# Reordering the first block's recurrent and attention stages: masks, score products, low parts and exponentials in another order

### Which function is being tuned?

```python
n = _rmsnorm(h, pre_mix_norm[l])
proj = jnp.einsum('btd,dn->btn', n, w_in[l])
(gq, gk, gv, gz, gb, ga, aq, ak, av, iq, ik, iw, gate_a, gate_b) = jnp.split(proj, split_at, axis=-1)
y_gdn = _gdn_branch(...)      # A + I is inverted for each chunk, then the state S is scanned
y_dsa = _dsa_branch(...)
merged = (jax.nn.sigmoid(gate_a) * jnp.einsum('btv,vd->btd', y_gdn, w_branch_gdn[l])
          + jax.nn.sigmoid(gate_b) * jnp.einsum('btv,vd->btd', y_dsa, w_branch_dsa[l]))
...
# in _gdn_branch
A = jnp.where(tri_strict, jnp.einsum('bhncd,bhnsd->bhncs', kb, k) * decay, 0.0)
Tm = lax.linalg.triangular_solve(A + eye, jnp.broadcast_to(eye, A.shape), left_side=True, lower=True, unit_diagonal=True)
...
# in _dsa_branch, for each block of 128 queries
s = jnp.einsum('bqhd,bsd->bqhs', qib, ki)
s = jnp.einsum('bqhs,bqh->bqs', jax.nn.relu(s), wib).astype(jnp.float32)
s = jnp.where(key_pos[None, None, :] <= posb[None, :, None], s, -jnp.inf)
_, idx = lax.top_k(s, topk)
...
p = jax.nn.softmax(jnp.where(valid, logits, -jnp.inf), axis=-1).astype(v.dtype)
o = jnp.einsum('bqgrk,bqkgd->bqgrd', p, v_sel)
```

### What does the change do?

Six things are moved. (1) GpSimd's products of queries and decay for groups 1 to 3 go from between the inverse's masks to the end of `delta_in`; the mask buffers MTs and the buffers Ys move to other addresses, so the first three masks now wait for the last turned values and for the last query product, and the first meta mask goes ahead of them, the others behind. (2) TensorE turns the four groups of solved blocks after gz's tiles 6 and 7, two groups each, where it did all four after tile 7. (3) In `index`, scores 6 to 11 all go ahead of the sums of heads, and scores 12 to 15 ahead of aq's first tile; TensorE's rows of heads go from after tile 3 to after tile 1. (4) ScalarE and VectorE follow: the low part of aq's second block goes to the middle of the scores, and VectorE also makes the low part of gate_a's first block, which GpSimd did. (5) GpSimd makes the low parts of aq's third and fourth blocks without waiting for the last score. (6) In attention, ScalarE does the exponential of an item before it copies the turned probabilities of an earlier one, and VectorE makes low parts one block further ahead and takes the remaining rotations in the first two items.

```diff
--- before.py
+++ after.py
@@ -402,7 +402,7 @@
             q.e.copy(hi_ring[:, b:b + m], ring[:, a:a + m]).then_inc(*q.did(("hi", of.tag, i)))
             q.cast[of.tag] = i + 1
 
-    POOL_LOW = [W.at["aq", 2], W.at["aq", 3], W.at["gate_a", 0]]
+    POOL_LOW = [W.at["aq", r] for r in range(2, 4)]
 
     def dve_low(q, upto, of=None):
 
@@ -513,7 +513,7 @@
     D, DT = at(2176, 17, P), at(4352, 17, P)
     dec, AT, nkb, kta, vb = [at(6528 + 2176 * j, 17, P) for j in range(5)]
     S1, S2 = at(17408, 8, P), at(18432, 8, P)
-    MTs, Ys = [at(23400 + 512 * j, 4, P) for j in range(3)], [at(24936 + 512 * j, 4, P) for j in range(3)]
+    MTs, Ys = [at(17408 + 512 * j, 4, P) for j in range(3)], [at(18944 + 512 * j, 4, P) for j in range(3)]
     metaMT, metaY = at(23040, P), at(23168, P)
 
     blocks, first_blocks = at(19456, 16, 16), at(19712, 16, 16)
@@ -1161,6 +1161,8 @@
         pool_l2(q, "gq", range(4, 8))
         pool_queries(q, groups[0])
         pool_blocks(q)
+        for g in groups[1:4]:
+            pool_queries(q, g)
         q.mark("delta_in")
 
 
@@ -1283,8 +1285,9 @@
                     pe_meta_a(q, {0: 1, 2: 2, 4: 4}[j])
                 if j in (3, 6):
                     pe_meta_b(q, {3: 2, 6: 4}[j])
-        for g in groups[0:4]:
-            pe_turn_blocks(q, g)
+                if j >= 6:
+                    pe_turn_blocks(q, groups[2 * j - 12])
+                    pe_turn_blocks(q, groups[2 * j - 11])
         pe_meta_a(q, 8)
 
     def act_base(q):
@@ -1296,8 +1299,9 @@
                 B.drop(("gz", j), ("gz", j))
                 if j in (2, 4):
                     act_meta(q, {2: 2, 4: 4}[j])
-        for g in groups[0:4]:
-            act_turn_blocks(q, g)
+                if j >= 6:
+                    act_turn_blocks(q, groups[2 * j - 12])
+                    act_turn_blocks(q, groups[2 * j - 11])
         act_meta(q, 8)
 
     def dve_base(q):
@@ -1367,19 +1371,17 @@
 
     def pool_mask(q, i):
         b, g = steps[i]
-        if i >= 3:
-            q.wait_ge(("ps", "y", i - 3))
+        q.wait_ge(*([("ps", "y", i - 3)] if i >= 3 else [("ps", "vT", 16), ("qd", 12)]))
         q.e.tensor_tensor(MTs[i % 3], AT[:, g[0]:g[-1] + 1, :], bc(cc(f"m{b}"), len(g)), ALU.mult).then_inc(*q.did(("mt", i)))
 
     def pool_inverse(q):
+        pool_meta_mask(q, 1)
         for i in range(3):
             pool_mask(q, i)
-        for b in (1, 2, 4, 8):
+        for b in (2, 4, 8):
             pool_meta_mask(q, b)
         for i in range(3, len(steps)):
             pool_mask(q, i)
-            if i < 6:
-                pool_queries(q, groups[i - 2])
 
     def act_inverse_turn(q, i):
         b, g = steps[i]
@@ -1487,7 +1489,7 @@
 
     def dve_scan(q):
         for r in range(2):
-            q.wait_ge(("ps", "S1", r), ("qd", 4), ("qd", 8))
+            q.wait_ge(("ps", "S1", r))
             q.e.tensor_copy(flat(S1[:, 4 * r:4 * r + 4, :]), B("S1", r)).then_inc(*q.did(("S1", r)))
             B.drop(("S1", r), ("S1", r))
         for c in range(2):
@@ -1655,15 +1657,13 @@
 
     def pe_index_in(q):
         for j in pe_tiles(q, "av", 0, "av", nX, 0, T, xn):
-            pe_scores(q, 6 * j, 6 + 3 * j)
+            pe_scores(q, 6 * j, 6 * j + 6)
         pe_heads_sums(q)
-        pe_scores(q, 9, 12)
         pe_values_turned(q)
+        pe_scores(q, 12, 16)
         for r in range(4):
             for j in pe_tiles(q, "aq", r, "aq", nX, NM, SEQ, xn):
-                if j == 0:
-                    pe_scores(q, 12, 16)
-                if j == 3:
+                if j == 1:
                     pe_heads_rows(q)
         q.mark("index")
 
@@ -1693,13 +1693,10 @@
             q.wait_ge(("ps", "avT", c), ("av0",))
             q.e.copy(av[0:n, c, :], B("avT", c)[0:n, 0:256]).then_inc(*q.did(("av", c)))
             B.drop(("avT", c), ("av", c))
-        act_high(q, W.at["aq", 0] + 2)
-        act_raw(q, "aq", 0, aq[:, 0, :], QN)
         act_scores(q, 12, 16)
         act_heads_root(q)
-        act_raw(q, "aq", 1, aq[:, 1, :], QN)
-        for r in range(1, 4):
-            if r == 2:
+        for r in range(4):
+            if r == 1:
                 act_heads_rows(q)
             act_high(q, W.at["aq", r] + 2)
             for j in (2 * r, 2 * r + 1):
@@ -1715,7 +1712,8 @@
         for h in range(8):
             n = 8 * qt + h
             w1 = iw[:, n:n + 1]
-            if n == 10:
+            if n == 12:
+                dve_low(q, W.at["av", 0] + 2)
                 dve_heads_sums(q)
             q.wait_ge(("rel", n))
             if h == 0:
@@ -1742,13 +1740,15 @@
             q.e.tensor_tensor(mb[:, qt, nk - P:nk], mb[:, qt, nk - P:nk], cc("CB", P, 2 * P), ALU.add).then_inc(*q.did(("mb", qt)))
 
     def dve_index_in(q):
-        dve_low(q, W.at["av", 0] + 2)
         dve_scores(q, 0)
         dve_scores(q, 1)
         dve_heads_inverse(q)
+        dve_low(q, W.at["aq", 1] + 2)
         dve_best(q)
         dve_ropes(q, [(("aq", 0), aq[:, 0, :], cc("sinA", NM))])
+        dve_low(q, W.at["aq", 2] + 2)
         dve_ropes(q, [(("aq", j), aq[:, j, :], cc("sinA", NM)) for j in range(1, 4)])
+        dve_low(q, W.at["aq", 3] + 2)
         q.mark("index")
 
     def dve_ropes_between(q):
@@ -1764,15 +1764,12 @@
         pool_heads_squared(q)
         q.e.memset(av[:, 0, :], 0.0).then_inc(*q.did(("av0",)))
         pool_heads(q)
+        for i in POOL_LOW:
+            pool_low(q, i)
         q.wait_ge(("ps", "idx", 15))
         for pt in dsa.PT:
             q.e.memset(pt[:, 0, :], 0.0).then_inc(*q.did(("pt0",)))
-        q.wait_ge(("score", 15))
-        pool_low(q, POOL_LOW[0])
-        pool_low(q, POOL_LOW[1])
-        pool_rope(q, ("aq", 0), aq[:, 0, :], cc("cosA", NM))
-        pool_low(q, POOL_LOW[2])
-        for j in range(1, 4):
+        for j in range(4):
             pool_rope(q, ("aq", j), aq[:, j, :], cc("cosA", NM))
         for j in range(4, 8):
             pool_rope(q, ("aq", j), aq[:, j, :], cc("cosA", NM))
@@ -1834,6 +1831,16 @@
     def act_attention(q, H, filler=iter(())):
         nm, N = H.name, len(H.items)
         for i in range(N + 5):
+            if i < N:
+                u, qt, nk = H.get(i)
+                s, pb = H.st[i % 4], H.Pb[i % 4]
+                src = H.L[i % 3][:, 0:nk] if u["bias"] is not None else B(nm, "qk", i)[:, 0:nk]
+                q.wait_ge(("top", nm, i))
+                if i >= 4:
+                    q.wait_ge(("ps", nm, "pt", i - 4))
+                q.e.activation(pb[:, 0:nk], src, ACT.Exp, bias=s[:, 0:1], accum_out=s[:, 1:2]).then_inc(*q.did(("exp", nm, i)))
+                if u["bias"] is None:
+                    B.drop((nm, "qk", i), ("exp", nm, i))
             if 0 <= i - 3 < N:
                 use, pt, ps = H.seen(i - 3), H.PT[(i - 3) % 3], B(nm, "pt", i - 3)
                 q.wait_ge(("ps", nm, "pt", i - 3))
@@ -1845,16 +1852,6 @@
                 j0, j1 = full[0], full[-1] + 1
                 q.e.copy(flat(pt[:, j0:j1, :]), ps[:, j0 * P:j1 * P]).then_inc(*q.did(("pt", nm, i - 3)))
                 B.drop((nm, "pt", i - 3), ("pt", nm, i - 3))
-            if i < N:
-                u, qt, nk = H.get(i)
-                s, pb = H.st[i % 4], H.Pb[i % 4]
-                src = H.L[i % 3][:, 0:nk] if u["bias"] is not None else B(nm, "qk", i)[:, 0:nk]
-                q.wait_ge(("top", nm, i))
-                if i >= 4:
-                    q.wait_ge(("ps", nm, "pt", i - 4))
-                q.e.activation(pb[:, 0:nk], src, ACT.Exp, bias=s[:, 0:1], accum_out=s[:, 1:2]).then_inc(*q.did(("exp", nm, i)))
-                if u["bias"] is None:
-                    B.drop((nm, "qk", i), ("exp", nm, i))
             if 0 <= i - 4 < N and H.get(i - 4)[1]:
                 u, o = H.get(i - 4)[0], (i - 4) // 2
                 q.wait_ge(("ps", nm, "o", o))
@@ -1914,10 +1911,9 @@
         for name, dst in GATED:
             for r in range(4):
                 for j in (2 * r, 2 * r + 1):
-                    if j % 2 == 0:
-                        dve_low(q, W.at[name, r] + 1)
-                    if n in (3, 5):
-                        next(between)
+                    if j % 2:
+                        dve_low(q, W.at[name, r] + 2)
+                    next(between, None)
                     q.wait_ge(("ps", name, j))
                     q.e.tensor_copy(dst[:, j, :], B(name, j)[:, 0:SEQ]).then_inc(*q.did((name, j)))
                     B.drop((name, j), (name, j))
@@ -1927,8 +1923,6 @@
                         dve_heads_split(q, NORMED.index(n - 2))
                     n += 1
                     yield
-        dve_low(q, W.at["wa", 1])
-        yield
 
     def act_branch_gates(q):
         n = 0
```

### Where does the old version spend its time?

The page is one execution under the profiler, slowest core; times in us unless marked ns, Lnnn a source line. Parts: engine busy times, 40 slices in busy tenths (PEclk is TensorE's granted clock), DMA queues, the critical chain, the costliest instruction groups (busy, mean ns, idle before and its releaser), DMA issues.

```text
span 1792.3 us, 26725 instructions
## 1 busy us (share of the span) xinstructions
PE 1772.3 (99%) x11347; PEld 1595.9 (89%) x11347; DVE 1385.4 (77%) x1634; ACT 1080.7 (60%) x1207; POOL 139.4 (8%) x142
## 2 busy tenths in 40 slices
PE   9999999999999999999999999999999999999997
PEld 8999999999988999998998888888888888888885
DVE  6895588577665766655687899988889898889897
ACT  7754455455534354444445787776777777777774
POOL 1454260000000100000120000000000000000000
PEclk9999999999999999999999999999999999999999
DMA  9341454656546645665462799999998999899993
GB/s 285 118 119 60 135 171 141 218 170 200 186 167 200 207 158 165 204 219 174 140 223 85 262 373 378 348 335 372 354 374 310 375 351 378 307 380 347 379 368 133
DMA packets 263592, 442.15 MB, mean 247 GB/s; under 512 B 11254, under 2 KB 135641, under 8 KB 263337
## 3 DMA queue, kind: packets, MB, share of 16 engines
q1 hardware_dynamic: 263464, 440.36, 70.8%
HBM read 436.89 MB, written 1.06 MB: 244 GB/s over the span
## 4 chain that ended last, share of the span: by engine, by line
PE 93%; DVE 4%; ACT 2%; issue 1%; DMA 0%; SPq 0%; DVEq 0%; ACTq 0%
PE bank L429 28%; PE bank L427 28%; PE bank L428 27%; DVE ring_r L417 1%; PE bank L3233 1%; PE bank L3150 1%; ACT hi_ring L402 1%; PE bank L2518 1%; PE bank L1344 1%; PE bank L1336 1%; DVE arena L919 1%; PE bank L1828 1%; PE bank L3357 0%; PE bank L2148 0%; PE bank L3358 0%
## 5 line engine op out<-in xcount | busy, mean ns | idle before, releaser
L417 DVE TENSOR_TENSOR ring_r<-ring,hi_ring 128x2048 fp32r<-128x2048 f32 x401 | 905.6, 2284 | 249.8 <-ACT hi_ring L402 249.8
L402 ACT CAST hi_ring<-ring 128x2048 fp32r<-128x2048 f32 (+1 forms) x404 | 757.5, 1903 | 140.0 <-PE bank L429 133.4
L427 PE MATMUL bank<-hi_ring,arena_r 128*128 128x512 f32 (+1 forms) x1526 | 568.9, 373 | 0.7 <-DVE ring_r L417 0.7
L428 PE MATMUL bank<-ring_r,arena_r 128*128 128x512 f32 (+2 forms) x1534 | 567.5, 370 | 0.0
L429 PE MATMUL bank<-hi_ring,arena_r 128*128 128x512 f32 (+1 forms) x1526 | 566.4, 371 | 0.0
L427 PE MATMUL bank<-ring_r,hi_ring 128*128 128x256 f32 (+1 forms) x1400 | 399.3, 285 | 0.0
L429 PE MATMUL bank<-ring_r 128*128 128x256 f32 (+1 forms) x1400 | 395.7, 283 | 0.0
L428 PE MATMUL bank<-ring_r,hi_ring 128*128 128x256 f32 (+1 forms) x1400 | 395.5, 283 | 0.0
L427 PEld LDWEIGHTS bank<-hi_ring,arena_r 128*128 128x128 f32 x1526 | 286.8, 188 | 52.5 <-DVE ring_r L417 2.4
L428 PEld LDWEIGHTS bank<-ring_r,arena_r 128*128 128x128 f32 (+1 forms) x1534 | 287.9, 188 | 51.0
L429 PEld LDWEIGHTS bank<-hi_ring,arena_r 128*128 128x128 f32 x1526 | 286.9, 188 | 50.3
(11 more groups left out here) (422 smaller groups left out, 1620.0 us busy)
## 6 DMA issues: line engine op xcount, KB each, us to landing
ring<-in_w_gu_moe SPq DMA_DIRECT2D x176, 1024.0 KB, 6.2
ring<-in_w_down_moe SPq DMA_DIRECT2D x88, 1024.0 KB, 5.3
ring<-in_w_in SPq DMA_DIRECT2D x31, 1024.0 KB, 5.7
ring<-in_w_gu_dense SPq DMA_DIRECT2D x22, 1024.0 KB, 5.2
ring<-in_w_up SPq DMA_DIRECT2D x16, 1024.0 KB, 5.4
ring<-in_w_down SPq DMA_DIRECT2D x16, 1024.0 KB, 5.1
ring<-in_w_in_a SPq DMA_DIRECT2D x10, 1024.0 KB, 5.8
ring<-in_w_down_dense SPq DMA_DIRECT2D x10, 1024.0 KB, 5.0
```

Source lines behind the costliest of these rows:

```text
L402: q.e.copy(hi_ring[:, b:b + m], ring[:, a:a + m]).then_inc(*q.did(("hi", of.tag, i)))
L417: q.e.tensor_tensor(ring_r[:, a:a + m], ring[:, a:a + m], hi_ring[:, b:b + m].bitcast(F32), ALU.subtract).then_inc(*q.did(("lo", of.tag, i)))
L427: q.e.matmul(ps, a[0], b[0], start=first, stop=False)
L428: q.e.matmul(ps, a[0], b[1], start=False, stop=False)
```

### How fast was the old version?

| | |
|---|---|
| median of 3 runs | 1795.53 us (1794.48 to 1796.31) |
| the profiled execution | 1794.48 us |
| its span in the trace | 1792.3 us |
| TensorE (PE) busy | 1772.3 us, 99% |
| VectorE (DVE) busy | 1385.4 us, 77% |
| ScalarE (ACT) busy | 1080.7 us, 60% |
| GpSimd (POOL) busy | 139.4 us, 8% |
| chain of work that ended last | PE 93%, DVE 4%, ACT 2%, issue 1% |

### What did the forecast say?

TensorE, busy 99% of the span and on 93% of the chain of waits, was taken as the bound. New waits of 1 + 0.6 + 0.5 + 0.7 = 2.8 us gave 1798.3 us, range 1793.0 to 1803.0.

### Faster or slower?

Run time went up by 0.56%.

The changed kernel takes 1804.45 us (1803.65 to 1809.61), the kernel before, timed beside it, 1794.48 us (1793.88 to 1796.31). The ratio is 1.0056, with a 95% interval from 1.0044 to 1.0068: about 10 us slower. The profiled execution of the changed kernel took 1806.83 us, so its trace shows some 12 us where the median shows 10.

What follows compares the result with a forecast made beforehand.

Steps and rivals of the forecast that it cites:

- Attention, sized at 0.7 us: Start of attention: two more VectorE low parts, 4.6 us, against some 3 us of TensorE slack; 0 to 1.5 us, say 0.7.
- The exponential, said to be off TensorE's path: In attention: ScalarE's earlier exponential shortens a chain that TensorE does not wait for; no term in the sum.
- The turns, sized at 0.6 us: Turned blocks after tile 6: wanted at about 140.9 us, second group's spreading ends at 141.5; 0.6 us of wait.
- The second meta mask, sized at 1 us: Base stage: behind three masks of 5.88 us, it ends near 129 us, needed at 128.12; about 1 us of wait.
- The index stage, sized at 0.5 us: Index stage: up to 2 us lost at the scores, 1.2 us won at aq's first tile; net about 0.5 us slower.
- scores that wait for banks: Index stage: three more scores ahead of the sums of heads wait for banks at VectorE's pace; costs up to 2 us.
- the 1.2 us forecast: Index stage: aq's first 12 matmuls, 2.30 us at clock 0.50, could run at twice the pace after all scores; gain 1.2.
- Each loss counted in full to the end of the program: Whole kernel: the stage losses were added straight to the total time, 2.8 us slower.

### Why was the prediction right in direction and wrong in size?

The forecast was 1798.3 us, 2.8 us slower, from 1793 to 1803; measured were 1804.45 us, 10 us slower. The direction was right. Of the four terms of the sum one did not come, and the other three were too small, in part because what made them was not what the forecast named. The main cause of the loss is VectorE's order in attention: low parts of the weight blocks one tile earlier, and the remaining rotations in the first two items. With that alone put back the kernel took 1798.44 us, a ratio of 1.0016 to the kernel before where the changed kernel has 1.0056, and in the traces attention went from 7.16 us lost to none. Stage losses below come from one trace each, against the kernel before.

- **Attention, sized at 0.7 us, lost 7.16.** The forecast counted two low parts, 4.6 us of VectorE's time, against a slack of 3 us, once, at the stage's start. It left two things out. The rotations of the last four heads, moved into the first two items, also stand ahead of the third item's maximum, which came 13.10 us after the stage's first product instead of 7.33; TensorE waited 0.6 and 2.2 us for the first probabilities, and after the longer wait ran at a mean granted clock of 0.69, about 1.3 us that two other runs with the same attention did not lose: they lost 5.43 and 5.67 us in all. And the low part moved from an even tile to the odd one ahead of it, where it stands in front of the subtraction that gives TensorE a bank: a wait of 0.7 us that came three times, at every second item, and that no slack at the start pays for. Putting only the rotations back removed the first waits and left 4.10 us: the three waits again, and one of 1.4 us from the rotations, which in their old place now stood ahead of such a subtraction. The low parts were not put back alone.
- **The exponential, said to be off TensorE's path, nearly is.** With ScalarE's old order in attention put back the kernel took 1804.41 us, as good as the same; the longest wait for the first probabilities fell from 2.2 to 1.7 us.
- **The turns, sized at 0.6 us, lost 3.83.** The forecast had TensorE reach the turns of the solved blocks 0.6 us before VectorE had spread the blocks out for them, and took the spreading's start from the kernel before. But the same change moved GpSimd's three masks beside VectorE's first substitutions, whose multiplies went from 0.16-0.19 us to 0.66, 1.02 and 1.03, and the spreading came 1.5 us later. TensorE waited 1.92 us, and ran the next stretch at a mean granted clock of 0.59, 3.94 us for a tile that takes 2.77. Neither part does it alone: with only the turns back the stage lost 0.86 us and the kernel took 1801.02 us; with only the masks back it lost 0.48 in the trace, though the median stayed at 1804.33 us and doesn't confirm it. The multiplies read two operands from SBUF, and the reductions between them, with one, stayed at 0.16 to 0.17 us. The Trainium skill, SBUF — State Buffer, section "Who interferes with whom", says that a VectorE instruction with two SBUF inputs contends with a GpSimd instruction that reads SBUF, and one with at most one such input, outside the two-port modes, does not; this trace agrees. The masks' buffers also moved to other addresses, and no run puts back only one of the two; but VectorE's rotation products in attention, whose buffers did not move, took 1.77 and 1.84 us beside GpSimd's and 0.75 us without.
- **The second meta mask, sized at 1 us, cost nothing.** It stands behind GpSimd's three masks, and the forecast had it come 1 us late for TensorE, with the masks at the 5.88 us that they took before. At their new place they took 3.79 us, and TensorE came to its product without a wait. What they cost fell on VectorE instead.
- **The index stage, sized at 0.5 us, lost 2.28 in the changed kernel's trace.** The cause named, scores that wait for banks, was not it: TensorE's waits at the scores were 0.5 us in all, and 0.3 before. The low clock lasted longer: mean granted clocks of 0.86 before and 0.80 after, over the 25 us from 220 us on, are about 7 and 10 us at half speed, so some 1.5 us lost, by an estimate from these. Nor did the projection aq, moved behind the scores, win back the 1.2 us forecast: the starts of its first 12 matmuls span 2.51 us in this trace and 2.44 before; in three other runs with the new order, 1.41 to 1.64. The size is not fixed: kernels with the same order lost 0.67 to 2.31 us, and their clock in that window was 0.86 where they lost 0.7 to 0.8 and 0.80 where they lost 2.2 to 2.3. With the old order put back the stage gained 1.0 us on the kernel before, at 0.93, and the run still took 1804.05 us. What sets the clock's return there is left open.
- **Each loss counted in full to the end of the program**, as the sum took it: that held. The lag was 12.94 us at the end of attention and 12.64 us near the end of the program.

### What carries over to other kernels?

Where one engine is busy 99% of the time, a reordering of its helpers has little to win and much to lose, and the price is read from what stands directly ahead of the next thing that engine waits for, not from the helper's share of busy time: a 2.28 us low part cost nothing in one tile and 0.7 us at every second item, three times, one tile earlier. When a step that repeats gets a new neighbour, multiply the wait by its count. And price a helper by where it will run: what it runs beside can set its own time and its neighbour's. A wait of 2 us on the busy engine can also lower its clock for the next stretch: here it did so at the turns of the solved blocks in all five traces with that wait, and in attention in two of four.

### What did the runs show of the hardware that was not expected?

- Small VectorE multiplies beside GpSimd's products of 128x512 took 0.66 to 1.03 us instead of 0.16 to 0.19; GpSimd's three took 3.79 us there, and 5.88 us where they had run before. Why they were shorter there is not shown.
- A wait of 1.92 us on TensorE was followed by a mean granted clock of 0.59 from 143.8 to 147.0 us; with the turns put back there was no such wait and the clock was 1.00 in the same stretch. A wait of 2.18 us in attention was followed by 0.69 to the next item in the changed kernel, and by 1.00 with the turns or the masks put back; a wait of 2.12 us there, with the index stage put back, by 0.62. The Trainium skill, TensorE: Matmul & The Clock Gate, section "What's actually happening", says that the hardware sets the clock by how busy TensorE has been recently; the first pair of traces agrees in direction, and the second shows that a wait's length alone does not tell.
